# Values per head in a hybrid RG-LRU and latent-attention layer: mix through W_uv and W_out instead of one combined weight

**Profiler page.** How to read it: one execution, slowest core, us unless ns; L and a number is a source line. 1 busy time by engine, 2 the same in 40 slices (tenths; PEclk the granted TensorE clock), 3 DMA queues, 4 the chain that set the end, 5 groups by cost and what they waited for, 6 DMA issues and landing times.

```text
span 1470.1 us, 34982 instructions; the slowest of 8 cores (1442.3 to 1470.1 us)
## 1 busy us (share of the span) xinstructions
PE 1283.2 (87%) x11792; PEld 974.2 (66%) x11792; DVE 602.2 (41%) x1267; ACT 859.0 (58%) x1846; POOL 232.7 (16%) x253
## 2 busy tenths in 40 slices
PE   3557877279989999999999999999999999999977
PEld 1445555167757767786878687868776777757756
DVE  3414245323564463457334534361434434251212
ACT  3436675153666557566656766677576766666512
POOL 2112211032003103100310031003100130003103
PEclk9768998689999999999999999999999999999989
DMA  8999999977736654563565245525443353318796
GB/s 219 147 82 113 106 127 131 155 166 197 217 104 177 202 180 123 172 205 103 150 180 171 102 145 164 172 93 152 154 135 119 101 150 116 121 58 264 188 270 211
DMA packets 99994, 225.69 MB, mean 154 GB/s; under 512 B 40560, under 2 KB 47344, under 8 KB 99824
## 3 DMA queue, kind: packets, MB, share of 16 engines
q1 hardware_dynamic: 73904, 199.16, 46.0%
q0 software_dynamic: 25920, 24.30, 16.1%
HBM read 235.99 MB, written 28.52 MB: 180 GB/s over the span
## 4 chain that ended last, share of the span: by engine, by line
PE 72%; DMA 14%; ACT 5%; issue 4%; DVE 3%; SPq 1%; POOL 0%; ACTq 0%; DVEq 0%; POOLq 0%
PE bank L759 15%; PE bank L778 14%; PE bank L660 7%; PE bank L678 7%; PE bank L661 7%; DMA wr<-wff_bf 7%; DMA V<-cckv 4%; PE bankM L585 4%; PE bankM L516 4%; PE bankM L583 2%; PE bankM L529 2%; DMA stg_in<-w_in 2%; PE bankM L497 1%; PE bankM L551 1%; PE bank L708 1%
## 5 line engine op out<-in xcount | busy, mean ns | idle before, releaser
L1004 ACT ACTIVATE PT<-bank 128x512 bf16<-128x512 f32 x576 | 335.0, 596 | 133.9 <-PE bank L661 98.7
L759 PE MATMUL bank<-xn2T,wr 128*128 128x256 bf16 x2048 | 249.7, 276 | 23.6 <-DMA wr<-wff_bf 14.5
L1491 POOL TENSOR_TENSOR hid<-rl 128x512 bf16<-128x512 f32 (+1 forms) x144 | 150.7, 1048 | 749.4 <-ACT rl L1043 539.0
L778 PE MATMUL bank<-wr,hid 128*128 128x256 bf16 x2072 | 252.4, 274 | 15.5 <-DMA wr<-wff_bf 13.5
L678 PEld LDWEIGHTS bank<-V,PT 128*128 128x128 bf16 x2176 | 166.3, 98 | 123.8 <-issue 7.6
L759 PEld LDWEIGHTS bank<-xn2T,wr 128*128 128x128 bf16 x2048 | 196.8, 99 | 54.9 <-issue 29.6
L778 PEld LDWEIGHTS bank<-wr,hid 128*128 128x128 bf16 x2072 | 197.8, 98 | 42.0 <-issue 18.7
L660 PE MATMUL bank<-qlatT,KT 128*128 128x512 bf16 x544 | 206.8, 380 | 15.0 <-ACT PT L1004 8.9
L678 PE MATMUL bank<-V,PT 128*128 128x129 bf16 x2176 | 210.8, 220 | 3.1 <-ACT PT L1004 2.9
L661 PE MATMUL bank<-qrT,krT 128*128 128x512 bf16 x544 | 206.8, 380 | 0.0
L1043 ACT ACTIVATE rl<-bank 128x512 f32<-128x512 f32 x128 | 76.6, 598 | 132.1 <-PE bank L759 131.7
(11 more groups left out here) (188 smaller groups left out, 1803.2 us busy)
## 6 DMA issues: line engine op xcount, KB each, us to landing
wr<-wff_bf SPq DMA_DIRECT2D x259, 512.0 KB, 4.2
x_in<-xp_all SPq DMA_DIRECT2D x33, 512.0 KB, 4.6
wff_bf<-w_ffn POOLq DMA_DIRECT2D x16, 1024.0 KB, 18.6
wt<-wff_bf SPq DMA_DIRECT2D x29, 512.0 KB, 9.2
x<-xp_all SPq DMA_DIRECT2D x16, 512.0 KB, 5.0
y_own<-ff_sb SPq DMA_DIRECT2D x16, 512.0 KB, 3.1
stg_in<-w_in SPq DMA_DIRECT2D x8, 720.0 KB, 5.5
V<-cckv POOLq DMA_DIRECT2D x16, 256.0 KB, 10.0
```

Source lines behind the costliest of these rows:

```text
L759: ins = pe.matmul(out[:, f2 * n:(f2 + 1) * n], w[:, ch, f2 * 128:(f2 + 1) * 128], t.xn2T[:, ch, 0:n], start=ch == 0, stop=ch == 7)
L778: ins = pe.matmul(out[:, tt * 256:(tt + 1) * 256], t.hid[:, fc, tt * 128:(tt + 1) * 128], w[:, fc % 8, :], start=fc == 0 and tt == 0, stop ...
L1004: act.activation(t.PT[u % 3][:, 0:n], src, AF.Exp, scale=ATTN_SCALE).then_inc(s["s_P"], 1)
L1491: pool.tensor_tensor(t.hid[:, 2 * i:2 * i + 2, 0:n], r, r, ALU.mult).then_inc(s["s_hid"], 1)
```

**Timings so far.**

- time, median of 3: 1472.35 us (1465.58 to 1477.08)
- profiled execution: 1471.6 us, span 1470.1 us
- cores: 1442.3 to 1470.1 us
- PE / PEld busy: 1283.2 us (87%) / 974.2 us (66%)
- DVE / ACT / POOL busy: 602.2 (41%) / 859.0 (58%) / 232.7 us (16%)
- chain that ended last: PE 72%, DMA 14%, ACT 5%, issue 4%, DVE 3%
- DMA: 225.69 MB, mean 154 GB/s

**Computes.**

```python
def trunk_layer(x, pos, ckv_past, krope_past, h0, conv0, lw):
    ...
    y_lru = h * jax.nn.gelu(gate)
    ...
    w_uk = w_ukv[..., :QK_NOPE]          # 8 heads x 64
    w_uv = w_ukv[..., QK_NOPE:]          # (128, 8, 64)
    q_lat = jnp.einsum('bthn,rhn->bthr', q_nope, w_uk)
    ...                                  # o_lat: attention over the 128-wide latents
    o_mla = jnp.einsum('bthr,rhv->bthv', o_lat, w_uv).reshape(B, T, MLA_W)

    mix = jnp.einsum('btc,cd->btd', jnp.concatenate([y_lru, o_mla], axis=-1), w_out)
    x = x + rms_norm(mix, g_post_mix)

    hid = jax.nn.relu(jnp.einsum('btd,df->btf', rms_norm(x, g_pre_mlp), w_up))
    ff = jnp.einsum('btf,fd->btd', jnp.square(hid), w_down)
    x = x + rms_norm(ff, g_post_mlp)
    return x, ckv_new, krope_new, h_last, conv_new
```

**Patch.** The combined weight goes. W_uv is copied once from the loaded w_ukv into bf16. After the transposes of a block's normalised attention output (olatT), a new step `v_mm` multiplies pairs of heads with their 128 columns of W_uv: four matmuls of 256 columns, which give both heads' values from both heads' latents; two VectorE copies (`omlaT_evict`) keep the halves that belong together. `mix_mm` then has four matmuls with omlaT where it had eight with olatT. The mix has 16 steps instead of 14. W_out is loaded as f32 by SyncE's queue through the staging tiles of w_in, in eight pieces, and copied to bf16 by VectorE (`comb`, 8 steps instead of 17); the two casting loads of GpSimd's queue go, as do 8 of the 32 transposes of the start, 16 products and their 16 copies. The residual rows have four buffers instead of three. PLAN is a new table of the same kinds of steps; its rows are left out here.

```diff
--- before.py
+++ after.py
@@ -27,8 +27,8 @@
 SAMPLE, PRE = -2, -1
 NA = 23
 NLRU = 17
-NMIX = 14
-NCOMB = 17
+NMIX = 16
+NCOMB = 8
 NUP = 16
 NDN = 35
 
@@ -102,33 +102,33 @@
 
 
 PLAN = (
...
 )
 
 def run_program(start, comb, fg, fg_sample, front, lru, mix, ff):
@@ -250,11 +250,11 @@
 
     t.front_off = [sb_ptr[0] + 4096 * n for n in range(5)]
     t.w_in_bf = sb("w_in_bf", [128, 8, NIN], BF16)
-    t.w_out_lru = sb("w_out_lru", [128, 4, D], BF16)
-    t.W_comb = sb("W_comb", [128, 8, D], BF16)
+    t.w_out_bf = sb("w_out_bf", [128, 8, D], BF16)
     t.front_off.append(sb_ptr[0])
     t.W_ql = sb("W_ql", [128, 2, 8, 128], BF16)
     t.W_qr = sb("W_qr", [128, 2, 8, 32], BF16)
+    t.W_uv = sb("W_uv", [128, 4, 128], BF16)
     t.Wa_bd = sb("Wa_bd", [128, 4, 128], BF16)
     t.Wi_bd = sb("Wi_bd", [128, 4, 128], BF16)
     t.gpostmix = sb("gpostmix", [128, D], F32)
@@ -314,12 +314,13 @@
     t.PT = [sb(f"PT{i}", [128, 512], BF16) for i in range(3)]
     t.rL = sb("rL", [128, 8], F32)
     t.olatT = sb("olatT", [128, 8, 128], BF16)
+    t.omlaT = sb("omlaT", [128, 4, 128], BF16)
     oln_off = sb_ptr[0]
     t.mix_sb = sb("mix_sb", [128, D], F32)
     t.oln = nc.alloc_sbuf_tensor_at("oln", [128, 8, 128], BF16, offset=oln_off)
 
     s0 = sb_ptr[0]
-    t.x1 = [sb(f"x1_{i}", [128, D], F32) for i in range(3)]
+    t.x1 = [sb(f"x1_{i}", [128, D], F32) for i in range(4)]
     t.xn2T = sb("xn2T", [128, 8, 256], BF16)
     t.wr = [sb(f"wr{i}", [128, 8, 256], BF16) for i in range(3)]
     t.hid = sb("hid", [128, 32, 256], BF16)
@@ -336,8 +337,6 @@
     t.ukv_f = sb("ukv_f", [128, 1024], F32, a_s)
     t.uqT = sb("uqT", [64, 2, 8, 128], BF16, a_s)
     t.ukT = sb("ukT", [64, 8, 128], BF16, a_s)
-    t.uvT = sb("uvT", [64, 8, 128], BF16, a_s)
-    t.wo_mla = sb("wo_mla", [64, 8, D], BF16, a_s)
     t.ident_f = sb("ident_f", [128, 128], F32, a_s)
     t.lam_e = sb("lam_e", [128, 4], F32, a_s)
 
@@ -358,12 +357,12 @@
 
 SEMS = [
 
-    "d_const", "d_gq", "d_gain", "d_pool_const", "d_wout", "d_stg0", "d_stg1", "d_ukv", "d_wup", "d_wdn", "d_x0", "d_x1", "d_tabr0", "d_tabr1",
+    "d_const", "d_gq", "d_gain", "d_pool_const", "d_stg0", "d_stg1", "d_ukv", "d_wup", "d_wdn", "d_x0", "d_x1", "d_tabr0", "d_tabr1",
     "d_x1r", "d_wr0", "d_wr1", "d_wr2", "d_kvout0", "d_kvout1", "d_krout0", "d_krout1", "d_y0", "d_y1",
     "d_hp", "d_cp", "d_sth", "d_stc", "d_hs", "d_cs",
     "d_V0", "d_V1", "d_V2", "d_kc0", "d_kc1", "d_kc2",
 
-    "s_memset", "s_win", "s_tr", "s_trc", "s_prod", "s_prodc_dve", "s_prodc_act", "s_wqr", "s_lam", "s_sp", "s_gms",
+    "s_memset", "s_win", "s_tr", "s_trc", "s_prod", "s_prodc_act", "s_wqr", "s_wout", "s_lam", "s_sp", "s_gms",
 
     "s_xs", "s_trx", "s_xnT",
 
@@ -374,7 +373,7 @@
 
     "s_S", "s_P", "s_PV", "s_on", "s_olt", "s_olat",
 
-    "s_mix", "s_mixstat", "s_mixn", "s_x1", "s_x1stat", "s_xs2", "s_x2t", "s_xn2T",
+    "s_vmm", "s_omla", "s_mix", "s_mixstat", "s_mixn", "s_x1", "s_x1stat", "s_xs2", "s_x2t", "s_xn2T",
 
     "s_up", "s_rl", "s_hid", "s_wd", "s_ffcp", "s_ffsq", "s_ffsum", "s_ffstat", "s_yt",
 
@@ -419,8 +418,9 @@
 
     eng.wait_ge(s["s_win"], 8)
     eng.wait_ge(s["s_wqr"], 1)
-    eng.wait_ge(s["s_prod"], 32)
-    eng.wait_ge(s["s_tr"], 32)
+    eng.wait_ge(s["s_wout"], 8)
+    eng.wait_ge(s["s_prod"], 16)
+    eng.wait_ge(s["s_tr"], 24)
     eng.wait_ge(s["s_sp"], 1)
 
 
@@ -451,14 +451,13 @@
         pe.wait_ge(s["d_const"], 16 * 4)
         n = 0
         jobs = [uq4[:, c, h, 0:64] for c in range(2) for h in range(8)]
-        for h in range(8):
-            jobs += [ukv3[:, h, 0:64], ukv3[:, h, 64:128]]
+        jobs += [ukv3[:, h, 0:64] for h in range(8)]
         for src in jobs:
             if n >= 2:
                 pe.wait_ge(s["s_trc"], n - 1)
             pe.transpose(bank[6 + n % 2][0:64, 0:128], src, t.ident_f[:]).then_inc(s["s_tr"], 1)
             n += 1
-        pe.wait_ge(s["s_trc"], 32)
+        pe.wait_ge(s["s_trc"], 24)
         n = 0
         for c in range(2):
             for h in range(8):
@@ -471,14 +470,7 @@
         pe.wait_ge(s["d_pool_const"], 16 * 18)
 
     def comb(i):
-
-        if i < 16:
-            if i == 0:
-                pe.wait_ge(s["d_wout"], 32)
-            if i >= 2:
-                pe.wait_ge(s["s_prodc_dve"], i // 2) if i % 2 == 0 else pe.wait_ge(s["s_prodc_act"], 16 + i // 2)
-            pe.matmul(bank[(F, O0 + 2)[i % 2]][:, :], t.uvT[:, i // 2, :], t.wo_mla[:, i // 2, i % 2 * 512:(i % 2 + 1) * 512],
-                      start=True, stop=True).then_inc(s["s_prod"], 1)
+        pass
 
 
     def norm_tr(i, b):
@@ -571,18 +563,27 @@
             ins = pe.transpose(mb[:, h * 128:(h + 1) * 128], t.oln[:, h, :], t.ident_bf[:])
         ins.then_inc(s["s_olt"], 1)
 
+    def v_mm(m):
+
+        pe.wait_ge(s["s_olat"], m + 4)
+        take(0, "s_omla", m + 1)
+        take(1, "s_omla", m + 1)
+        for c in range(4):
+            ins = pe.matmul(t.mm[:, c * 256:(c + 1) * 256], t.W_uv[:, c, :], t.olatT[:, 2 * c:2 * c + 2, :].rearrange("p h t -> p (h t)"),
+                            start=True, stop=True)
+        ins.then_inc(s["s_vmm"], 1)
+
     def mix_mm(m):
         pe.wait_ge(s["s_y"], m + 1)
-        pe.wait_ge(s["s_olat"], m + 4)
+        pe.wait_ge(s["s_omla"], m + 1)
         if m == 0:
-            pe.wait_ge(s["s_prodc_dve"], 8)
-            pe.wait_ge(s["s_prodc_act"], 24)
+            pe.wait_ge(s["s_wout"], 8)
         for dh in range(2):
             mk, _ = take(dh, "s_mixn", m + 1)
             for ct in range(4):
-                pe.matmul(mk[:, :], t.y_lruT[m % 2][:, ct, :], t.w_out_lru[:, ct, dh * 512:(dh + 1) * 512], start=ct == 0, stop=False)
-            for h in range(8):
-                ins = pe.matmul(mk[:, :], t.olatT[:, h, :], t.W_comb[:, h, dh * 512:(dh + 1) * 512], start=False, stop=h == 7)
+                pe.matmul(mk[:, :], t.y_lruT[m % 2][:, ct, :], t.w_out_bf[:, ct, dh * 512:(dh + 1) * 512], start=ct == 0, stop=False)
+            for c in range(4):
+                ins = pe.matmul(mk[:, :], t.omlaT[:, c, :], t.w_out_bf[:, 4 + c, dh * 512:(dh + 1) * 512], start=False, stop=c == 3)
             ins.then_inc(s["s_mix"], 1)
 
     def mix_tr(m):
@@ -639,8 +640,10 @@
         if k == 2 and j:
             out_tr(j)
         elif k == 4:
+            v_mm(j)
+        elif k == 6:
             mix_mm(j)
-        elif k == 12:
+        elif k == 14:
             mix_tr(j)
 
 
@@ -669,8 +672,6 @@
             kb, hh = (i - 2) // 2, (i - 2) % 2
             if i == 2:
                 pe.wait_ge(s["s_on"], p + 4)
-                if p == 0:
-                    pe.wait_ge(s["s_prodc_act"], 24)
             pe.wait_ge(s["s_P"], u + 1)
             for j in range(4):
                 h = 4 * hh + j
@@ -746,8 +747,6 @@
                 pe.wait_ge(s["s_xn2T"], 2 * k + nb)
                 if k:
                     pe.wait_ge(s["s_ffcp"], 4 * k)
-                else:
-                    pe.wait_ge(s["s_prodc_dve"], 8)
             elif k < LAST:
                 pe.wait_ge(s["s_rl"], 16 * k + i)
             elif i >= 4:
@@ -801,18 +800,16 @@
         own.sig(act.activation(t.lam_e[:], t.vecs[:, :, 7], AF.Exp, scale=-1.0))
         own.wait()
         act.activation(t.lam_e[:], t.lam_e[:], AF.Ln, bias=t.onecol).then_inc(s["s_lam"], 1)
-        for n in range(32):
+        for n in range(24):
             act.wait_ge(s["s_tr"], n + 1)
-            dst = t.uqT[:, n // 8, n % 8, :] if n < 16 else (t.ukT, t.uvT)[n % 2][:, (n - 16) // 2, :]
+            dst = t.uqT[:, n // 8, n % 8, :] if n < 16 else t.ukT[:, n - 16, :]
             act.copy(dst, bank[6 + n % 2][0:64, 0:128]).then_inc(s["s_trc"], 1)
         for n in range(16):
             act.wait_ge(s["s_prod"], n + 1)
             act.copy(t.W_ql[:, n // 8, n % 8, :], bank[M[n % 2]][:, 0:128]).then_inc(s["s_prodc_act"], 1)
 
     def comb(i):
-        if i > 0 and i % 2 == 0:
-            act.wait_ge(s["s_prod"], 16 + i)
-            act.copy(t.W_comb[:, i // 2 - 1, 512:1024], bank[3][:, :]).then_inc(s["s_prodc_act"], 1)
+        pass
 
 
     def norm_sq(b):
@@ -927,7 +924,7 @@
 
     def x1_sq(m):
         act.wait_ge(s["s_x1"], m + 1)
-        own.sig(act.activation(t.mix_sb[:].bitcast(BF16)[:, 1024:2048], t.x1[m % 3][:], AF.Square, scale=D ** -0.5, accum_out=stat[:, 12:13]))
+        own.sig(act.activation(t.mix_sb[:].bitcast(BF16)[:, 1024:2048], t.x1[m % 4][:], AF.Square, scale=D ** -0.5, accum_out=stat[:, 12:13]))
 
     def x1_stat(m):
         rstd(stat[:, 12:13], stat[:, 13:14]).then_inc(s["s_x1stat"], 1)
@@ -986,13 +983,13 @@
             root_exp(i, k - 13, n)
 
     def mix(k, j):
-        if k == 5:
+        if k == 7:
             mix_sq(j)
-        elif k == 6:
+        elif k == 8:
             mix_stat(j)
-        elif k == 8:
+        elif k == 10:
             x1_sq(j)
-        elif k == 9:
+        elif k == 11:
             x1_stat(j)
 
     def exp_unit(u, use, n, bias):
@@ -1092,14 +1089,14 @@
```

(82 more changed lines are left out.)

**Outcome.** New time over old: 0.9682, so faster.

The changed kernel takes 1422.38 us (median of 4, the quickest 1418.81), the kernel before 1470.61 us on the same chip: ratio 0.9682, 95% interval 0.9640 to 0.9723, so 47 us less. One of these four runs took 1581.77 us; such slow runs, in which the cores are granted a lower clock, come whatever the kernel, and all ratios leave them out. The profiled execution took 1424.1 us, its span is 1422.5 us. In a later series the same pair had ratio 0.9698 (0.9673 to 0.9723).

The account below looks back on a forecast made before the run. TensorE was taken to bound the kernel from 368 us on, DMA before 294 us. From 1472.35 us, 20 for the mix and 7 for the loads came off and 1 was added: 1446 us, range 1426 to 1463.

Parts of the forecast that it names:

- the arithmetic: Mix: eight matmuls become four per half, v_mm adds 0.43 us; 1.3 us less per block, about 20 us in TensorE-bound stages.
- the loads: Before 294 us: GpSimd's queue loses two 1,024 KB loads, SyncE's gets 4 MB of f32; 3 to 12 us less, likeliest 7.
- nothing for the order: New table of steps: can put scores and feed-forward under v_mm, its copies and mix_mm; no gain of its own in the sum.
- 1 us back: Last block, ahead of the last tile: the wait from v_mm through two copies to mix_mm may show, costing 1 us.
- TensorE bounds the kernel from 368 us on: Middle and last stages: TensorE is busy for 903.95 of 932 us and 143.96 of 170 us.
- the strongest way to the other side: Mix banks held by v_mm until copied: 2 us more idle TensorE per block, 34 us, 1480 us; slower had chance 0.05.
- DMA sets the pace: Before 294 us: from 257 us TensorE is busy for 7.86 us, DMA share 0.99; the stage ends waiting 36.98 us for weights.
- the combination is worth nothing: Start: sixteen combination products and their copies fall away, worth nothing in a stage that waits for DMA.
- eight casts: End of the first stage: the first feed-forward weights come after GpSimd's queue has done cache loads and eight casts; wait 36.98 us.
- the fourth residual buffer: Residual rows: a fourth buffer lets a load start one block earlier; counted as nothing.
- the new link: Mix: v_mm, two VectorE copies, then mix_mm, two table steps long; coverable by other work, 1 us at the last block only.

**Why the prediction had the direction and the arithmetic right, and the size of the gain wrong.**

The prediction was 1446 us with a range of 1426 to 1463; the kernel took 1422 us. The main cause of the outcome is threefold: new arithmetic in the mix (about 20 us) and a new order of steps (about 17 us behind the first feed-forward result), both measured by runs of their own, and a first feed-forward result that comes 12 us earlier, which the new order and the new start gave together. The sum had 20 us for the arithmetic, 7 us for the loads, nothing for the order and 1 us back: 26 us, against 47 measured.

1. The prediction said that TensorE bounds the kernel from 368 us on. Right. It was busy for 904 of 932 us before, and stays at 98% with less to do.

2. It said that in the mix eight matmuls become four for each half and four of 256 columns come in, 1.3 us less for each block, about 20 us. Right. Four matmuls take 0.86 us where eight took 1.73, and the four of 256 columns take 0.44. With the eight matmuls put back under the new order (with W_out's rows as weights, which keeps the work and not the result), the ratio to the kernel before rose from 0.968 to 0.984, 22 us. And the kernel with the new order and all of the old work needed 19 us more from the first relu to the end than the changed one, with 46,080 columns more, which are 19 us at 2.4 GHz. A single matmul of 512 columns shows 379 ns in the profile, but one starts every 216 ns, and only the second number prices work that is taken out of a full stream. The Trainium skill, in TensorE: Matmul & The Clock Gate, section Single matmul latency, gives (398 + N) / 2.4 ns for one alone at full clock, which is 379 ns for 512 columns; the trace has the same figure, though it models the ends of matmuls, so that this is no second measurement.

3. It counted nothing for the new order of steps as such: the order can put scores and feed-forward under the new matmuls and their two copies, and otherwise it was only a risk. This is the step that failed. The first half held: TensorE waited for the copies twice, 3.3 us, on every core of the changed kernel. But the order gave more than cover. The kernel before with the new order and a fourth buffer, and all its old work (the recurrent part reads its weights from the combined weight's place, which makes room for the buffer and changes the result only), needed 1141 us from the first relu to the last copy where the old order needed 1158 to 1160: 17 us, with as many columns. 11 us of it are idle time of TensorE (49.8 to 39.0 us); the rest fits its work being broken 52 times in place of 82, an estimated 8 us. The waits that went are those of scores, values and feed-forward for ScalarE: 13.8 us from 400 to 900 us before, on one core, and 1.1 us with the new order and the old work. They stood in the trace of before: the 932 us of the middle stage held 28 us in which TensorE was not busy. The prediction read these 28 us as a sign of how tight the stage was, and not as room that an order can win.

4. It gave as the strongest way to the other side that the new matmuls hold both mix banks until the copies are done, 34 us in all, 1480 us. That did not come, but it is the true price of a wrong order. With the new arithmetic and the new start under the old order, where the mix's matmuls followed one step behind the new ones, the kernel took 1.0173 of the time before, 25 us more than before and about 72 us more than with the new order. TensorE waited for the copies for 34.5 us, up to 5.8 us at a time, behind VectorE's norm and convolution, and after such a wait the next four matmuls took 1.87 us in place of 0.86, at a granted clock of 0.58. A longer distance between the two within the old order was not run.

5. It said that DMA sets the pace ahead of the first feed-forward weights, that the W_out loads moved to SyncE's queue give 3 to 12 us, likeliest 7, and that the combination is worth nothing. The first result came at 283.1 in place of 295.4 us, 12 us, the edge of this range; but the range was met by luck, as the reason given for it is not borne out. With W_out cast by GpSimd's queue again and no combination, the first result came at 279.6 us, no later than in the changed kernel of another series (279.3 us), and the kernel's time was 5 to 7 us longer with overlapping intervals. The 1,024 packets of 2 KB that the casting loads needed sum up to 27 us of all 16 engines, the 1,024 of 4 KB of the f32 loads to 20 us. What the prediction overlooked is what else the first weights wait behind. It had them wait for eight casts. In the kernel before the eighth had landed at 224 us; the first weights were issued at 253 us and landed at 291, one us behind the 14th cast, which shares the engines and had landed 11.5 us behind the 13th. The new order issues that 14th cast behind the first result. The new start alone shows no gain: under the old order the first result came at 287.1 us with it and at 288.2 us without, in two series. The new order alone shows none either: with all of the old work, and the combination packed into six steps, it came at 294.9 us. With both it came 12 us earlier. What a move of the 14th cast by itself is worth, and what the sixteen products are, stays open: no run changed either alone. The Trainium skill, in DMA: Bandwidth & Descriptors, section Queues, rings and completion order, says that each engine takes turns between the queues that have work for it; no run here shows the turns themselves.

6. It counted nothing for the fourth residual buffer. Right as a time: alone it has ratio 0.9996 (0.9963 to 1.0029). But it is what the new order stands on. The new table has the load of the fourth block's row ahead of the last three weight pieces of the first tile, on the same queue; with three buffers that load would wait for the end of the first tile, which needs those pieces. This follows from the order of the code; no run shows it. And the buffer's 4 KB for each partition come from the weights: W_comb and w_out_lru took 24 KB, w_out_bf, W_uv and omlaT take 18. So the new arithmetic saved columns and gave the space on which a better order stands.

7. It allowed 1 us for the new link at the last block. Not seen: TensorE waited for the copies only before 250 us, and its idle time from the start of the last tile is the same as before, 10 us.

**What to carry to other kernels.**

Where a bounding engine is busy for 97% of a stage, the last 3% are still a price: sum its waits by releaser before you call a new order of steps neutral, and count them in the range. A change that adds a link between engines has to be judged together with the distance that the order leaves for it; the same arithmetic was worth 20 us with that distance, and with too little of it the kernel ended 25 us behind the old one. For a load that other transfers delay, count what stands in all queues ahead of it, and not only what its semaphore names: here the first weights landed 67 us after the cast that they needed. And look at what a smaller set of weights frees: here the space for one more buffer, worth nothing alone, is what the better order stands on.

**What the runs showed of the hardware.**

A wait has a second price. In the kernel with the new arithmetic under the old order, after TensorE had been busy for 1.55 of 5 us, the granted clock over the next 7 us was 0.58, and four matmuls of 512 columns took 1.87 us where the same four take 0.86 us at full clock: with the four that followed, 3.58 us went for eight matmuls that take 1.72, so the wait cost almost 2 us more after it had ended. The granted clock was at 1.2 GHz for most of these 7 us, and back at 2.4 GHz when the last eight matmuls of the mix ran. By the clock records, TensorE's work at the lower clock cost 12 us behind the first relu in this kernel and 7 us in the changed one, so an estimated 5 of the 72 us between the two orders are of this kind.

A packet's time is a price of its moment. On the same queue of the changed kernel a packet of 4 KB took 0.215 us as the mean over the span, and 0.313 us while the W_out loads were under way in the busy start.
